# Two 32-tile up projections: each product as two 64-row halves in two PSUM banks, summed at eviction

## The chip, the cores and the metric

One core of a Trainium2 chip runs the whole program. The metric is the device time of one execution in microseconds (us). The kernel before took 1264.12 us (median of three runs, 1262.39 to 1265.3). TensorE (PE) multiplies, VectorE (DVE) and ScalarE (ACT) do elementwise work, GpSimd (POOL) sums squares for the norms, and SyncE (SP) issues the weight transfers.

## The reference, cut to what matters

Two blocks of two layers each run over one sequence: the first on 272 tokens (16 meta tokens and 256 real ones), the second on the 256 real ones, with a width of 1024. The change touches only the MLP of the second block, which stands in it twice:

```python
def rms_norm_2(x, g):
    x32 = x.astype(jnp.float32)
    y = x32 * lax.rsqrt(jnp.mean(x32 * x32, axis=-1, keepdims=True) + EPS)
    return y.astype(x.dtype) * g

def sq_relu_mlp(h, w_up, w_down):
    return jnp.square(jax.nn.relu(h @ w_up)) @ w_down

x = x + sq_relu_mlp(rms_norm_2(x, ln_mlp[i]), mlp_w_up[i], mlp_w_down[i])
```

w_up is 1024 x 4096 and w_down is 4096 x 1024, in float32.

## The kernel before

Everything is kept transposed: features lie on the 128 partitions and tokens in the free dimension. A linear layer is a list of output tiles of 128 features; `mlp_up0` and `mlp_up1` have 32 tiles each, with 8 chunks of 128 inputs per tile. Every tile has one piece of weights, 128 x 1024 float32 (512 KB).

To get near float32 accuracy at the rate of float32r (fp32r in the profile), each operand is split into a rounded high part and a low rest, and each chunk takes three products, `w_hi*x_hi`, `w_hi*x_lo` and `w_lo*x_hi` (L314, L315, L316), all summed in one PSUM bank. A tile of an up projection is thus 24 products, each a load of 128 x 128 weights (PEld) and a matmul of 256 columns (PE), and the two up projections are 2 x 32 x 24 = 1536 products.

A piece of weights goes through a ring of four slots. SP loads it into `raw` (L2555); ACT writes `w_hi` (`act_round`, L261), three pieces ahead of the tile that it serves, and waits before it until TensorE has let go of the slot, which is when the tile before ends; DVE writes `w_lo` (`dve_rest`, L270); TensorE waits on `lo_ready` for it (L304).

The eviction of an up tile in `dve_mlp` is one instruction on DVE, which reads the bank, cuts at zero and multiplies by `rstd` (L2160, into `vr`). ACT squares it twice in `act_mlp` (L2181 into `av`, L2183 into `m_hi`), and DVE writes `m_lo` a tile later (L2151). The accumulators rotate over four banks, `bank[(tile0 + t) % 4]`, so TensorE may begin tile t when tile t-4 is evicted (L300). Each engine's program is written out by hand, one loop pass for four tiles.

The norm's weight is multiplied into x before the projection, and `rstd` follows at the eviction. So tile 0 starts without it: after tile 0 TensorE sums the squares over the partitions with one float32 product (`norm_sum`, L327), ACT takes the root (L369, with a table load) and DVE the reciprocal (L376, `dve_rstd`), before the first eviction.

Other places split rows already: in `pair_scores` (L1597) two attention heads lie on partitions 0 to 63 and 64 to 127, and their score products, plain float32 with 64 rows of weights, alternate between the two halves and write to two banks. A float32 product is recorded as two instructions (two passes), a float32r product as one.

Of the kernel before, what the change touches and what calls it, by code (L numbers as in the profile page):

```python
# [9 lines left out]
ALU = mybir.AluOpType  # L10
ACT = mybir.ActivationFunctionType
# [3 lines left out]
P = 128  # L15
# [3 lines left out]
SEQ = 256  # L19
T = META + SEQ  # L20
DFF = 2816
DFF2 = 4096
# [24 lines left out]
RING = 4  # L47
# [54 lines left out]
def build(nc, x_t, weights, params_d, consts_d, rel_scratch, out_t):  # L102
    ctx = ExitStack()
    with ctx:
        sems = {}

        def S(name):
            if name not in sems:
                sems[name] = ctx.enter_context(nc.semaphore(name))
            return sems[name]  # L110
# [21 lines left out]
        w_hi = sb("w_hi", [P, RING, SLOT], F32R)  # L132
        w_lo = sb("w_lo", [P, RING, SLOT], F32R)
# [7 lines left out]
        rstd = sb("rstd", [P, T])  # L141
# [5 lines left out]
        cb = sb("cb", [P, 2, T])  # L147
        sg = sb("sg", [P, 2, T])
        vr = sb("vr", [P, 2, T])
# [38 lines left out]
        lo_ready = S("lo_ready")  # L188
        piece_used = S("piece_used")
        evac_done = S("evac_done")  # L190
# [28 lines left out]
        SECOND = set(name for name, *_ in LINEARS[8:])  # L219

        LAG = 2

        def cols(name, t=0):

            if name == "swa_out" or (name == "up1" and t % 2 == 0):
                return META - LAG, SEQ + LAG
            return (META, SEQ) if name in SECOND or name in ("up1", "down1") else (0, T)

        def inputs(name, c, t=0):

            a, n = cols(name, t)
            if name in NORMS:
                return x_hi[:, c, a:a + n], x_lo[:, c, a:a + n]
            if name in ("down0", "down1"):
                return a_hi[:, c, a:a + n], a_lo[:, c, a:a + n]
            if name in ("mlp_down0", "mlp_down1"):
                return m_hi[:, c, :], m_lo[:, c, :]
            if name == "dsa_k":
                c += 2
            return y_hi[:, c, a:a + n], y_lo[:, c, a:a + n]  # L240
# [33 lines left out]
        def wait_tile(eng, lin, t, i=0, step=0):  # L274

            if lin.per_piece > 1 and t % lin.per_piece < lin.per_piece - 1:
                inner = PART0[lin.name] + t // lin.per_piece * (lin.per_piece - 1) + t % lin.per_piece + 1
                eng.wait_ge(S("part_done"), inner)
                return
            pieces = (t // lin.per_piece + 1) * lin.per_tile  # L280
            eng.wait_ge(piece_used, lin.piece0 + pieces + i * (step * lin.per_tile // lin.per_piece))

        def tile_bank(lin, t):
            if lin is LIN["mix_in"] and t >= Q0:
                return bank[t % 2]
            if lin in (LIN["swa_in"], LIN["moba_in"]):
                return bank[(lin.tile0 + t) % 2]
            return bank[(lin.tile0 + t) % BANKS]

        def pe_tile(pe, lin, t, i=0, step=0, ready=None, part=None):  # L290


            a, n = cols(lin.name, t)
            out = tile_bank(lin, t)[:, 0:n]
            part = part or (0, lin.chunks)
            if part[0] == 0 and lin.tile0 + t >= BANKS:

                two = lin in (LIN["swa_in"], LIN["moba_in"]) or (lin is LIN["mix_in"] and t >= Q0)
                behind = 2 if two else BANKS
                pe.wait_ge(evac_done, lin.tile0 + t - behind + 1 + i * step)  # L300
            for q in range(lin.per_tile):
                g = lin.piece0 + t // lin.per_piece * lin.per_tile + q
                slot = g % RING
                pe.wait_ge(lo_ready, g + 1 + i * (step * lin.per_tile // lin.per_piece))  # L304
                k = lin.chunks // lin.per_tile
                for c in range(max(0, part[0] - q * k), min(k, part[1] - q * k)):
                    w0 = (t % lin.per_piece * k + c) * P
                    whi, wlo = w_hi[:, slot, w0:w0 + P], w_lo[:, slot, w0:w0 + P]
                    chunk = q * k + c
                    if ready is not None:  # L310
                        ready(chunk)
                    xh, xl = inputs(lin.name, chunk, t)
                    end = chunk == lin.chunks - 1
                    nc.tensor.matmul(out, whi, xh, start=(chunk == 0), stop=False)  # L314
                    nc.tensor.matmul(out, whi, xl, start=False, stop=False)  # L315
                    mm = nc.tensor.matmul(out, wlo, xh, start=False, stop=end)  # L316
                if t % lin.per_piece == lin.per_piece - 1 and part[0] < (q + 1) * k <= part[1]:
                    mm.then_inc(piece_used, 1)
                elif lin.per_piece > 1 and t % lin.per_piece < lin.per_piece - 1:
                    mm.then_inc(S("part_done"), 1)  # L320
# [1825 lines left out]
        def dve_mlp(dve, name):  # L2146
            lin = LIN[name]

            def low(t, i):
                dve.wait_ge(a_hi_ready, ACT0[name] + t + 1 + 4 * i)  # L2150
                nc.vector.tensor_tensor(m_lo[:, t + 4 * i, :], av[:, t % 2, 0:SEQ],  # L2151
                                        m_hi[:, t + 4 * i, :].bitcast(F32),
                                        ALU.subtract).then_inc(a_lo_ready, 1)

            def slot(t, i):
                dve_rest(dve, lin.piece0 + t + AHEAD, i, 4)
                if t == 0:
                    dve_rstd(dve, name)
                wait_tile(dve, lin, t, i, 4)
                nc.vector.scalar_tensor_tensor(out=vr[:, t % 2, 0:SEQ], in0=tile_bank(lin, t)[:, 0:SEQ],  # L2160
                                               scalar=0.0, in1=rstd[:, 0:SEQ], op0=ALU.max,
                                               op1=ALU.mult).then_inc(evac_done, 1)
                if t:
                    low(t - 1, i)

            mlp_rounds(dve, lin, slot)
            low(lin.tiles - 1, 0)

        def act_mlp(act, name):
            lin = LIN[name]  # L2170

            def slot(t, i):
                act_round(act, lin.piece0 + t + AHEAD, i, 4)
                if t == 0:
                    act_std(act, name)
                else:
                    squares(t - 1, i)

            def squares(t, i):
                act.wait_ge(evac_done, lin.tile0 + t + 1 + 4 * i)  # L2180
                nc.scalar.activation(av[:, t % 2, 0:SEQ], vr[:, t % 2, 0:SEQ],  # L2181
                                     ACT.Square).then_inc(S("mlp_sq"), 1)
                nc.scalar.activation(m_hi[:, t + 4 * i, :], vr[:, t % 2, 0:SEQ],  # L2183
                                     ACT.Square).then_inc(a_hi_ready, 1)

            mlp_rounds(act, lin, slot)
            squares(lin.tiles - 1, 0)
# [621 lines left out]
```

## Time and profile before

| What | Value |
|---|---|
| median of three runs | 1264.12 us (1262.39 to 1265.3) |
| span of the profiled execution | 1260.5 us |
| TensorE matmul busy | 1232.7 us (98%) |
| VectorE busy | 877.4 us (70%) |
| ScalarE busy | 674.4 us (54%) |
| first up projection, tiles 1 to 31 | from 792.6 to 881.3 us of the span |
| second up projection, tiles 1 to 31 | from 1071.7 to 1160.4 us |

The span covers the program's own instructions; 3.6 us lie around it in the median. In a timeline row the first number is the start and the second the duration. The duration of a matmul is modelled and runs past the start of the next one, so the pace of TensorE is read from one start to the next and not from durations or from its busy share. PEld are its weight loads. "<-" in brackets names what ended an idle time.

### The profile page before, as it was taken

Reading aid. Unit: us, or ns where it says so; the run is one execution under the profiler, and the core shown is the slowest. Engines: PE = TensorE matmul, PEld = TensorE weight load, DVE = VectorE, ACT = ScalarE, POOL = GpSimd, SP = SyncE. Lnnn points to the kernel's source line nnn. Section 1 sums busy time; section 2 is a strip of 40 time slices with the busy share of each in tenths; the row PEclk is TensorE's granted clock in tenths of the full one; section 3 lists DMA queues with packets and bytes.
Section 4 is the critical chain, followed back from the end, with each engine's and each line's share of the span. In section 5 each row is a group of like instructions: output and inputs, shape, how many; then the busy total and the mean of one; then the engine's idle time right before and its main releaser. Section 6 shows DMA issues by size and latency. Waiting matters only on the chain.

```text
span 1260.5 us, 27678 instructions
## 1 busy us (share of the span) xinstructions
PE 1232.7 (98%) x10504; PEld 1198.0 (95%) x10504; DVE 877.4 (70%) x1614; ACT 674.4 (54%) x1212; POOL 181.8 (14%) x203
## 2 busy tenths in 40 slices
PE   7999999999999989999999999999999999999997
PEld 7889999999999879999999999999999979999997
DVE  7687578777555969888756667876455797776443
ACT  7766345555434656555545555655444586655432
POOL 0343150000113324000021004100011105000100
PEclk9999999999999999999999999999999999999999
DMA  7323257665643326655653444655555623655652
GB/s 289 100 86 105 87 158 223 206 192 193 202 152 122 101 87 206 190 184 188 218 175 126 148 151 132 203 184 185 184 185 181 201 85 117 196 187 173 196 184 68
DMA packets 60599, 206.42 MB, mean 164 GB/s; under 512 B 6112, under 2 KB 14560, under 8 KB 60384
## 3 DMA queue, kind: packets, MB, share of 16 engines
q1 hardware_dynamic: 56192, 200.85, 49.7%
q10 hardware_dynamic: 4320, 4.35, 1.1%
q8 instruction: 61, 1.00, 0.3%
q14 instruction: 26, 0.21, 0.1%
HBM read 200.99 MB, written 4.19 MB: 163 GB/s over the span
## 4 chain that ended last, share of the span: by engine, by line
PE 90%; DVE 6%; ACT 2%; issue 1%; DMA 1%; POOL 0%; DVEq 0%; SPq 0%; ACTq 0%
PE bank L314 27%; PE bank L316 27%; PE bank L315 27%; DVE cb L681 1%; DVE w_lo L270 1%; PE bank L1620 1%; PE bank L1597 1%; PE bank L1610 1%; DMA raw<-w_mix_in 1%; ACT w_hi L261 0%; ACT sm_d L1684 0%; DVE sm_d L1638 0%; PE bank L1933 0%; PE bank L1272 0%; PE bank L1266 0%
## 5 line engine op out<-in xcount | busy, mean ns | idle before, releaser
L270 DVE TENSOR_TENSOR w_lo<-raw,w_hi 128x1024 fp32r<-128x1024 f32 (+1 forms) x358 | 457.7, 1280 | 194.4 <-ACT w_hi L261 193.3
L261 ACT ACTIVATE w_hi<-raw 128x1024 fp32r<-128x1024 f32 (+1 forms) x358 | 387.6, 1085 | 287.4 <-PE bank L316 281.4
L314 PE MATMUL bank<-x_hi,w_hi 128*128 128x256 f32 (+2 forms) x1784 | 513.8, 288 | 8.4 <-DVE x_lo L390 7.7
L316 PE MATMUL bank<-x_hi,w_lo 128*128 128x256 f32 (+2 forms) x1784 | 507.8, 285 | 0.0
L315 PE MATMUL bank<-x_lo,w_hi 128*128 128x256 f32 (+2 forms) x1784 | 507.6, 285 | 0.0
L314 PEld LDWEIGHTS bank<-x_hi,w_hi 128*128 128x128 f32 x1784 | 337.4, 189 | 10.7 <-DVE w_lo L270 7.7
L316 PEld LDWEIGHTS bank<-x_hi,w_lo 128*128 128x128 f32 x1784 | 337.5, 189 | 0.0
L315 PEld LDWEIGHTS bank<-x_lo,w_hi 128*128 128x128 f32 x1784 | 336.7, 189 | 0.4
L314 PE MATMUL bank<-m_hi,w_hi 128*128 128x256 f32 x512 | 144.1, 281 | 0.0
L315 PE MATMUL bank<-m_lo,w_hi 128*128 128x256 f32 x512 | 144.1, 281 | 0.0
L316 PE MATMUL bank<-m_hi,w_lo 128*128 128x256 f32 x512 | 144.1, 281 | 0.0
L404 POOL TENSOR_TENSOR acc<-h 128x272 f32<-128x272 f32 x8 | 8.8, 1098 | 663.8 <-DVE h L438 663.8
L314 PE MATMUL bank<-a_hi,w_hi 128*128 128x272 f32 (+1 forms) x352 | 100.1, 284 | 0.0
L316 PE MATMUL bank<-a_hi,w_lo 128*128 128x272 f32 (+1 forms) x352 | 99.9, 284 | 0.0
L315 PE MATMUL bank<-a_lo,w_hi 128*128 128x272 f32 (+1 forms) x352 | 99.8, 284 | 0.0
L316 PEld LDWEIGHTS bank<-m_hi,w_lo 128*128 128x128 f32 x512 | 96.4, 188 | 0.0
L315 PEld LDWEIGHTS bank<-m_lo,w_hi 128*128 128x128 f32 x512 | 96.4, 188 | 0.0
L314 PEld LDWEIGHTS bank<-m_hi,w_hi 128*128 128x128 f32 x512 | 96.4, 188 | 0.0
L406 POOL TENSOR_TENSOR sq<-h 128x272 f32<-128x272 f32 x55 | 58.9, 1072 | 227.3 <-DVE h L438 225.8
L385 ACT ACTIVATE x_hi<-h,prm 128x272 fp32r<-128x272 f32 x64 | 32.7, 522 | 103.0 <-DVE h L438 103.0
L314 PE MATMUL bank<-y_hi,w_hi 128*128 128x256 f32 (+2 forms) x296 | 86.1, 291 | 1.5 <-DVE w_lo L270 1.0
L315 PE MATMUL bank<-y_lo,w_hi 128*128 128x256 f32 (+2 forms) x296 | 84.3, 285 | 0.0
(328 smaller groups left out, 1697.1 us busy)
## 6 DMA issues: line engine op xcount, KB each, us to landing
raw<-w_up SPq DMA_DIRECT2D x88, 512.0 KB, 4.3
raw<-w_mlp_up SPq DMA_DIRECT2D x64, 512.0 KB, 4.3
raw<-w_mlp_down SPq DMA_DIRECT2D x64, 512.0 KB, 3.5
raw<-w_down SPq DMA_DIRECT2D x32, 704.0 KB, 4.1
raw<-w_mix_in SPq DMA_DIRECT2D x29, 512.0 KB, 4.1
raw<-w_moba_in SPq DMA_DIRECT2D x24, 512.0 KB, 4.2
raw<-w_swa_in SPq DMA_DIRECT2D x12, 512.0 KB, 3.3
raw<-w_mix_out SPq DMA_DIRECT2D x8, 512.0 KB, 3.3
```

The source lines that it names most:

```text
L261: nc.scalar.activation(w_hi[:, slot, 0:WIDTHS[g]], raw[:, slot, 0:WIDTHS[g]], ACT.Copy).then_inc(hi_ready, 1)
L270: nc.vector.tensor_tensor(w_lo[:, slot, 0:WIDTHS[g]], raw[:, slot, 0:WIDTHS[g]], w_hi[:, slot, 0:WIDTHS[g]].bitcast(F32), ALU.subtract).th ...
L314: nc.tensor.matmul(out, whi, xh, start=(chunk == 0), stop=False)
L315: nc.tensor.matmul(out, whi, xl, start=False, stop=False)
L316: mm = nc.tensor.matmul(out, wlo, xh, start=False, stop=end)
L385: nc.scalar.activation(x_hi[:, c, :], h[:, c, :], ACT.Copy, scale=norm_w(name, c)).then_inc(x_hi_ready, 1)
L404: ins = nc.gpsimd.tensor_tensor(acc[:], h[:, c, :], h[:, c, :], ALU.mult)
L406: pool_link(pool, nc.gpsimd.tensor_tensor(sq[:], h[:, c, :], h[:, c, :], ALU.mult))
L681: nc.vector.scalar_tensor_tensor(out=cb[:, u % 2, :], in0=g[:, tap:tap + T], scalar=dn_w(tap, u), in1=cb[:, u % 2, :], op0=ALU.mult, op1=A ...
L1597: mm = nc.tensor.matmul(at.score_bank(2 * p + j)[:, c0:c0 + w], at.q(p, r, g), at.k(p, r, g), start=g == 1 or not at.masked, stop=not at.m ...
L1610: tr = nc.tensor.transpose(TURN_BANKS[j][:, dst:dst + P], at.slot(u)[:, c:c + P], ident)
L1620: mm = nc.tensor.matmul(at.out(p)[r, q0:q0 + w], at.v(p, j, chunk), at.pt[:, p % 2, j, src:src + w], start=(chunk == 0), stop=(chunk == 1 ...
```

## The change

`HALVED` names the two up projections, and `pe_tile` hands them to a new function. Each of the 24 products of a tile becomes two, of rows 0 to 63 and of rows 64 to 127, issued one after the other. The lower rows sum into `bank[2 + t % 2]`, the upper ones into `bank[5 + t % 2]`, so each tile has two accumulators and there are two sets of them; TensorE waits at tile t for the eviction of tile t-2. The eviction becomes three steps: ACT copies the upper bank to `cb`, DVE adds it to the lower bank into `sg` (this frees the banks), and, after `m_lo` of the tile before, DVE does the cut and the scaling out of `sg`. ACT's squares wait on that last step through a new semaphore.

```diff
--- before.py
+++ after.py
@@ -219,6 +219,8 @@
         SECOND = set(name for name, *_ in LINEARS[8:])
 
         LAG = 2
+        HALVED = {"mlp_up0": 0, "mlp_up1": DFF2 // P}
+        ROW_HALVES = (slice(0, 64), slice(64, 128))
 
         def cols(name, t=0):
 
@@ -285,11 +287,42 @@
                 return bank[t % 2]
             if lin in (LIN["swa_in"], LIN["moba_in"]):
                 return bank[(lin.tile0 + t) % 2]
+            if lin.name in HALVED:
+                return bank[2 + t % 2]
             return bank[(lin.tile0 + t) % BANKS]
 
+        def upper_bank(t):
+
+            return bank[5 + t % 2]
+
+        def pe_tile_halved(pe, lin, t, i=0, step=0, ready=None):
+
+            n = SEQ
+            outs = (tile_bank(lin, t)[:, 0:n], upper_bank(t)[:, 0:n])
+            pe.wait_ge(evac_done, lin.tile0 + t - 1 + i * step)
+            g = lin.piece0 + t
+            slot = g % RING
+            pe.wait_ge(lo_ready, g + 1 + i * step)
+            for c in range(lin.chunks):
+                if ready is not None:
+                    ready(c)
+                xh, xl = inputs(lin.name, c, t)
+                whi, wlo = w_hi[:, slot, c * P:(c + 1) * P], w_lo[:, slot, c * P:(c + 1) * P]
+                first, last = c == 0, c == lin.chunks - 1
+                for r, out in zip(ROW_HALVES, outs):
+                    nc.tensor.matmul(out, whi[r, :], xh[r, :], start=first, stop=False)
+                for r, out in zip(ROW_HALVES, outs):
+                    nc.tensor.matmul(out, whi[r, :], xl[r, :], start=False, stop=False)
+                for r, out in zip(ROW_HALVES, outs):
+                    mm = nc.tensor.matmul(out, wlo[r, :], xh[r, :], start=False, stop=last)
+            mm.then_inc(piece_used, 1)
+
         def pe_tile(pe, lin, t, i=0, step=0, ready=None, part=None):
 
 
+            if lin.name in HALVED:
+                pe_tile_halved(pe, lin, t, i, step, ready)
+                return
             a, n = cols(lin.name, t)
             out = tile_bank(lin, t)[:, 0:n]
             part = part or (0, lin.chunks)
@@ -2157,11 +2190,15 @@
                 if t == 0:
                     dve_rstd(dve, name)
                 wait_tile(dve, lin, t, i, 4)
-                nc.vector.scalar_tensor_tensor(out=vr[:, t % 2, 0:SEQ], in0=tile_bank(lin, t)[:, 0:SEQ],
-                                               scalar=0.0, in1=rstd[:, 0:SEQ], op0=ALU.max,
-                                               op1=ALU.mult).then_inc(evac_done, 1)
+                dve.wait_ge(S("upper_copied"), HALVED[name] + t + 1 + 4 * i)
+                nc.vector.tensor_tensor(sg[:, t % 2, 0:SEQ], tile_bank(lin, t)[:, 0:SEQ], cb[:, t % 2, 0:SEQ],
+                                        ALU.add).then_inc(evac_done, 1)
                 if t:
                     low(t - 1, i)
+                dve.wait_ge(evac_done, lin.tile0 + t + 1 + 4 * i)
+                nc.vector.scalar_tensor_tensor(out=vr[:, t % 2, 0:SEQ], in0=sg[:, t % 2, 0:SEQ],
+                                               scalar=0.0, in1=rstd[:, 0:SEQ], op0=ALU.max,
+                                               op1=ALU.mult).then_inc(S("up_scaled"), 1)
 
             mlp_rounds(dve, lin, slot)
             low(lin.tiles - 1, 0)
@@ -2175,9 +2212,12 @@
                     act_std(act, name)
                 else:
                     squares(t - 1, i)
+                wait_tile(act, lin, t, i, 4)
+                nc.scalar.activation(cb[:, t % 2, 0:SEQ], upper_bank(t)[:, 0:SEQ],
+                                     ACT.Copy).then_inc(S("upper_copied"), 1)
 
             def squares(t, i):
-                act.wait_ge(evac_done, lin.tile0 + t + 1 + 4 * i)
+                act.wait_ge(S("up_scaled"), HALVED[name] + t + 1 + 4 * i)
                 nc.scalar.activation(av[:, t % 2, 0:SEQ], vr[:, t % 2, 0:SEQ],
                                      ACT.Square).then_inc(S("mlp_sq"), 1)
                 nc.scalar.activation(m_hi[:, t + 4 * i, :], vr[:, t % 2, 0:SEQ],
```

## Rows read from the trace of the kernel before

**Rows 1.** The page: busy time by engine; the chain that ended last, by engine

```profile
PE 1232.7 (98%) x10504; PEld 1198.0 (95%) x10504; DVE 877.4 (70%) x1614; ACT 674.4 (54%) x1212; POOL 181.8 (14%) x203
...
PE 90%; DVE 6%; ACT 2%; issue 1%; DMA 1%; POOL 0%; DVEq 0%; SPq 0%; ACTq 0%
```

**Rows 2.** Windows of both up projections: length, busy (count) by engine, clock, DMA, GB/s

```profile
792.60:883.00 90.40, 90.40 (x762) 90.27 (x762) 65.71 (x98) 54.15 (x98) 0.03 (x1) 1.00 0.59 190
1071.70:1162.30 90.60, 90.60 (x766) 90.50 (x765) 65.95 (x98) 54.37 (x98) 0.08 (x1) 1.00 0.60 189
```

**Rows 3.** Timeline of TensorE (start us, us), one weight load between two products

```profile
801.38 0.28 PE L314 MATMUL bank<-x_hi,w_hi 128*128 128x256 f32 x1
801.50 0.28 PE L315 MATMUL bank<-x_lo,w_hi 128*128 128x256 f32 x1
...
801.39 0.19 PEld L315 LDWEIGHTS bank<-x_lo,w_hi 128*128 128x128 f32 x1
```

**Rows 4.** Timeline of ACT, then DVE, a steady tile of the first up projection

```profile
804.78 1.06 ACT L261 ACTIVATE w_hi<-raw 128x1024 fp32r<-128x1024 f32 x1 [1.17 <-PE bank L316]
...
806.05 0.40 ACT L2183 ACTIVATE m_hi<-vr 128x256 f32 x1
807.62 1.06 ACT L261 ACTIVATE w_hi<-raw 128x1024 fp32r<-128x1024 f32 x1 [1.17 <-PE bank L316]
...
804.78 0.42 DVE L2160 SCALAR_TENSOR_TENSOR vr<-bank,rstd 128x256 f32<-128x256 f32 x1 [0.52 <-PE bank L316]
805.12 0.42 DVE L2151 TENSOR_TENSOR m_lo<-av,m_hi 128x256 f32 x1
805.87 1.23 DVE L270 TENSOR_TENSOR w_lo<-raw,w_hi 128x1024 fp32r<-128x1024 f32 x1 [0.34 <-ACT w_hi L261]
```

**Rows 5.** Timeline of TensorE, two float32r products with 512 columns

```profile
1016.41 0.39 PE L2456 MATMUL bank<-w_lo,y_hi 128*128 128x512 f32 x1
1016.64 0.39 PE L2454 MATMUL bank<-w_hi,y_hi 128*128 128x512 f32 x1
```

**Rows 6.** TensorE around one `pair_scores`: timeline, then its forms by line

```profile
684.38 0.28 PE L316 MATMUL bank<-x_hi,w_lo 128*128 128x256 f32 x1
684.59 0.92 PE L1597 MATMUL bank<-qm 64*128 64x256 f32 x8
685.44 0.44 PE L2108 MATMUL bank<-cst,qm 128*128 128x128 f32 x2
...
L1597 PE MATMUL bank<-qm x8: 269/324/480, 740.6 to 741.2; 64*128 64x256 f32 x4, 64*128 64x128 f32 x4
```

**Rows 7.** Pieces of the chain: float32 products with all 128 rows, back to back

```profile
46.22 1.48 PE bank L1266 x6
47.70 1.78 PE bank L1272 x16
```

**Rows 8.** Start of both up projections: timeline of PE, DVE and ACT

```profile
792.40 0.28 PE L316 MATMUL bank<-x_hi,w_lo 128*128 128x256 f32 x1
...
793.34 0.28 PE L315 MATMUL bank<-x_lo,w_hi 128*128 128x256 f32 x1
...
794.77 1.74 DVE L376 RECIPROCAL rstd<-std 128x256 f32<-128x256 f32 x1
796.54 0.42 DVE L2160 SCALAR_TENSOR_TENSOR vr<-bank,rstd 128x256 f32<-128x256 f32 x1
...
797.00 0.42 ACT L2181 ACTIVATE av<-vr 128x256 f32<-128x256 f32 x1 [2.16 <-DVE vr L2160]
...
801.94 1.06 ACT L261 ACTIVATE w_hi<-raw 128x1024 fp32r<-128x1024 f32 x1 [0.91 <-PE bank L316]
...
1075.69 0.42 DVE L2160 SCALAR_TENSOR_TENSOR vr<-bank,rstd 128x256 f32<-128x256 f32 x1
...
1081.05 1.06 ACT L261 ACTIVATE w_hi<-raw 128x1024 fp32r<-128x1024 f32 x1 [0.87 <-PE bank L316]
```

**Rows 9.** The page's DMA issues: count, KB each, us to landing

```profile
raw<-w_mlp_up SPq DMA_DIRECT2D x64, 512.0 KB, 4.3
```

## Prediction

> **What bounds the kernel now.** I read the page first: TensorE is busy 98% of the span, and the chain that ended last runs over it for 90% [rows 1]. A busy share says little of TensorE, because modelled matmul ends overlap, so the second view is the windows of the two up projections. Their columns are PE, PEld, DVE, ACT, POOL: TensorE and its weight loads fill both stretches, DVE works 65.7 of 90.4 us and ACT 54.2, the granted clock is 1.00 (the 2.4 GHz level) and the DMA engines are busy for 0.59 [rows 2]. Third, the timeline of a steady tile gives the pace: ACT starts the next piece whenever a tile ends, at 804.78 and at 807.62, so a tile takes 2.84 us, and a product 2.84/24 = 118.3 ns [rows 4]. The reader should see there that ACT and DVE both wait for TensorE each tile (1.17 and 0.52 us) and never the other way. Both up projections are bound by 1536 products at 118.3 ns, 181.7 us of the span. The time moves with this pace, or with a wait of TensorE, and with nothing else.
>
> What is in the 118.3 ns? 256 columns at 2.4 GHz are 106.7 ns, so 11.6 ns come on top. The next weight load starts 0.01 us after a product starts and the next product 0.12 us after it [rows 3], so loads already lie under the product before. With 512 columns (213.3 ns) the step is 0.23 us, some 17 ns on top by rounded rows [rows 5]: the extra does not vanish when the load has twice the time to finish, so it is not the load's length that is exposed but a cost of each float32r product.
>
> **Products and loads, split.** The change adds 1536 matmuls and 1536 loads (10504 matmul records become about 12040) and takes no column away: each half still streams 256 columns, and in the row groups 0 to 63 and 64 to 127 every group still has 24 products to stream for a tile. Before, one instruction did that for both groups. So even if the halves run wholly side by side, a pair needs the 106.7 ns of a whole product. There is no gain in the split as such; it can only lie in the 11.6 ns.
>
> Do the halves run side by side? `pair_scores` shows it for plain float32. It has eight 64-row passes, four of 256 and four of 128 columns. A full-row float32 pass of 128 columns takes 1.78/16 = 111.3 ns, 0.87 ns a column [rows 7]. One after the other the eight would take (4x256 + 4x128) x 0.87 = 1.34 us; side by side 0.67 us. The next operation starts 0.85 us after the first [rows 6]. Below 1.34, so they overlap, with 0.18 us of filling and draining left. No row shows float32r with 64 rows. The bounds for a pair are therefore: below, 106.7 ns (the extra gone); above, 2 x 118.3 = 236.6 ns (no overlap). I take 118.3, unchanged, because the nearest rows, the float32 halves, show neither gain nor loss against float32 with all rows beyond the fill: 0.67 us is made with the full-row price, and the 0.18 left is a single fill and drain. Each nanosecond of this term is worth 1.54 us.
>
> The Trainium skill speaks against the change here. "TensorE: Matmul & The Clock Gate", in the table "Why this matters for your kernels", says that a matmul with few rows takes as long as one with 128, and that the gain of row tiles is only their running at once; with all 128 rows in use before, its gain would be nothing, as in my sum. The same page, Part 3, "The mechanism", says that a weight load overlaps matmuls in flight only when its row group differs. That would favour the change, but before it would make a product of some 107 + 107 ns, and the trace does not agree: loads of the same rows overlap, at 118.3 ns.
>
> **Changes of shape.** Going into halves and out again has a price. Into `pair_scores` the step is 0.21 us (684.38 to 684.59) instead of 0.12, and inside it are the 0.18 us named above: 0.27 us for in and out [rows 6]. An up projection goes into halves at tile 0 and out at the down projection, and out and in once more around `norm_sum`. Around that one 0.94 us pass from the product at 792.40 to the one at 793.34 [rows 8], against 0.12 + 2 x 256 x 0.87 ns + 0.12 = 0.68 us: 0.26 us are paid already for the change between float32r and float32, and the change of shape may fall into that. So 0.27 to 0.54 us for each projection, 0.5 to 1.1 us in all; I take 0.8, the middle. The skill's "TensorEngine Tiling (Array Packing)", "Key Properties", says that a change of tiling mode drains TensorE; the rows agree, at about 0.14 us each.
>
> **Two sets of accumulators in place of four banks.** Tile 2 now waits for the eviction of tile 0, which sits behind the reciprocal on DVE. ACT saw tile 3 end at 801.94, so tile 1 ended 5.68 us earlier, at 796.26. The reciprocal ends at 796.51 and the first DVE eviction runs from 796.54 to 796.96 [rows 8]. The new add takes its place (0.42 us, taken from that row), so TensorE waits 0.70 us. In the second projection tile 1 ends at 1081.05 - 5.68 = 1075.37 and the eviction at 1075.69 + 0.42 = 1076.11: 0.74 us. Its restart is not covered by a product before; I add one unhidden start, about 0.13 us, half of the 0.26 above. Together 0.70 + 0.74 + 2 x 0.13 = 1.7 us. ACT's copy of tile 0 is hidden: ACT stands idle for 2.16 us before its first square [rows 8]. Behind the waiting add on DVE are the scaling of tile 0 and the low part of piece 4, due only at tile 4, 5.7 us later.
>
> In the steady state nothing waits. Counted from the end of a tile: ACT copies for 0.40 (the price of its other 256-column steps), rounds the next piece for 1.06 and squares twice for 0.80, 2.26 of 2.84 us. DVE has 3 x 0.42 + 1.23 = 2.49 us [rows 4]. In order: copy to 0.40; add to 0.85, which frees the banks 2.0 us before TensorE wants them; `m_lo` and scaling to 1.7; squares to 2.5; `w_lo` from 1.7 to 2.95, and the next add is not due before 2.84 + 0.43. DVE keeps 0.3 us a tile. If that cover went, a tile would cost what DVE lacks. A weight slot in `raw` is freed 2.95 us after a tile's end instead of 2.32 (805.87 + 1.23 - 804.78) [rows 4]; a transfer lands in 4.3 us [rows 9], so at 7.3, and ACT wants it at 4 x 2.84 = 11.4. Hidden. The last tile's `m_lo`, some 0.9 us later, is wanted by the last chunk of the first down tile, 96 products behind. Hidden.
>
> **Sum.** The span of 1260.5 us and 3.6 us around it make 1264.1 us, the median. Pace 0, waits at tile 2 +1.7, changes of shape +0.8: 1266.6 us.
>
> **Rivals.** (B) The extra shrinks. A pair whose halves have their own loads and starts could hide the 11.6 ns of one half under the other. For it: the cost is per instruction and not per column [rows 3, 5], and full-row float32 passes of 106.7 ns take 111.3, 4.6 on top [rows 7]. Against it: each row group still has its own 24 exchanges in sequence. At 111.3 ns the gain is 7.0 x 1.536 = 10.8 us: 1264.1 - 10.8 + 2.5 = 1255.8 us; at the floor of 106.7, 1248.8. It decides for faster once the pair falls below 115.1 ns, where it pays the 2.5 us and another 2.5. A tile at 111.3 takes 2.67 us, still above DVE's 2.49.
>
> (C) Float32r halves don't run at once, so the change doesn't do what it says: 1536 x 118.3 ns more, 1266.6 + 181.7 = 1448.3 us. Against it stand the float32 halves [rows 6]; for it, that those passes stream a column in 0.87 ns and float32r in about half of that, so two float32r halves would write the banks at twice the rate that any row shows.
>
> (D) The halves overlap, but the extra grows, since two instructions pay it instead of one and share the way to the array: half of 11.6 ns more gives +8.9, 1275.5 us; all of it +17.8, 1284.4 us.
>
> **How the numbers follow.** Forecast, pace within 1.5 ns of before and so 1264.5 to 1269 us: 0.45. B: 0.25. D: 0.15. C: 0.11. Something else late, such as DVE with its 0.3 us a tile: 0.04. A measurement tells about 0.2% here, 2.5 us, so faster is below 1261.6 and slower above 1266.6, on which the forecast lies: I give its 0.45 half to each. Faster: 0.22 of B. Same: 0.22 and 0.03 of B, 0.25. Slower: 0.23 + 0.15 + 0.11 + 0.04 = 0.53. The range takes in B down to 109.5 ns (1253) and most of D (1282), and leaves out C and the ends.
>
> **What would show it.** Starts of matmuls in pairs a few nanoseconds apart, and a pair each 118 ns, so 2.84 us between the evictions; if 2.67, B; if about 5.7, C. A wait of about 0.8 us of TensorE on the eviction of tile 0, once in each projection. DVE busy some 27 us more and ACT 26 us more in all, with no wait of TensorE on them later. The forecast is wrong if the pace moves by over 1.5 ns, or if a weight piece or an eviction comes late in the steady tiles.

## The result: 1266.49 us against 1263.22, ratio 1.0019

The changed kernel takes 1266.49 us (median of 12 runs), the kernel before 1263.22 us (12 runs): a ratio of 1.0019 with a 95% interval of 1.0012 to 1.0027, some 2.4 us slower (1.5 to 3.4); the two medians taken by themselves lie 3.3 us apart. The forecast was 1266.6 us from 1264.1, 2.5 us slower.

The page of the profile after, in the form of [rows 1]:

```profile
span 1263.5 us, 31052 instructions
...
PE 1236.8 (98%) x12040; PEld 1200.3 (95%) x12040; DVE 894.4 (71%) x1678; ACT 700.0 (55%) x1276; POOL 182.6 (14%) x203
...
PE 87%; DVE 8%; ACT 2%; issue 1%; DMA 1%; POOL 0%; DVEq 0%; SPq 0%; ACTq 0%
```

TensorE has 12040 matmul records, 1536 more, and is still most of the chain, 87% in place of 90%; DVE has 8% in place of 6%. DVE is busy 17.0 us more, ACT 25.6 us.

The windows of the two up projections, which answer to [rows 2] (PE, PEld, DVE, ACT, POOL, clock, DMA share, GB/s):

```profile
792.60:883.00 90.40, 89.88 (x1505) 89.07 (x1501) 73.74 (x126) 65.97 (x127) 0.55 (x1) 1.00 0.58 188
1071.70:1162.30 90.60, 90.23 (x1514) 89.56 (x1512) 74.12 (x128) 66.74 (x127) 1.66 (x3) 1.00 0.57 187
```

Twice as many TensorE instructions lie in the same time and the clock is unchanged; only TensorE now has small holes, 90.40 - 89.88 and 90.60 - 90.23 us. A steady tile, ACT and then DVE, which answers to [rows 4]:

```profile
806.38 0.39 ACT L2216 ACTIVATE cb<-bank 128x256 f32<-128x256 f32 x1 [0.49 <-PE bank L317]
...
809.22 0.39 ACT L2216 ACTIVATE cb<-bank 128x256 f32<-128x256 f32 x1 [0.57 <-PE bank L317]
...
806.79 0.43 DVE L2194 TENSOR_TENSOR sg<-bank,cb 128x256 f32<-128x256 f32 x1 [0.54 <-ACT cb L2216]
...
807.47 0.42 DVE L2199 SCALAR_TENSOR_TENSOR vr<-sg,rstd 128x256 f32<-128x256 f32 x1
...
809.63 0.43 DVE L2194 TENSOR_TENSOR sg<-bank,cb 128x256 f32<-128x256 f32 x1 [0.61 <-ACT cb L2216]
```

From one copy of ACT to the next, 806.38 to 809.22, it is 2.84 us, as before. ACT still waits 0.57 us for TensorE and DVE 0.61 us for ACT's copy; neither makes TensorE wait. The products themselves, two halves in each row (x2):

```profile
830.07 0.28 PE L315 MATMUL bank<-x_lo,w_hi 64*128 64x256 f32 x2
830.19 0.28 PE L317 MATMUL bank<-x_hi,w_lo 64*128 64x256 f32 x2
```

Where TensorE loses time are four kinds of places, here in the order of the first projection, in which only tile 2's wait has a releaser:

```profile
790.08 0.28 PE L349 MATMUL bank<-y_hi,w_lo 128*128 128x256 f32 x1
790.29 0.39 PE L313 MATMUL bank<-x_hi,w_hi 64*128 64x256 f32 x2
790.51 0.28 PE L315 MATMUL bank<-x_lo,w_hi 64*128 64x256 f32 x2
...
793.11 0.28 PE L317 MATMUL bank<-x_hi,w_lo 64*128 64x256 f32 x2
793.32 0.70 PE L360 MATMUL bank<-acc,cst 128*128 128x256 f32 x2
793.95 0.39 PE L313 MATMUL bank<-x_hi,w_hi 64*128 64x256 f32 x2
794.17 0.28 PE L315 MATMUL bank<-x_lo,w_hi 64*128 64x256 f32 x2
...
796.74 0.28 PE L317 MATMUL bank<-x_hi,w_lo 64*128 64x256 f32 x2
797.54 0.39 PE L313 MATMUL bank<-x_hi,w_hi 64*128 64x256 f32 x2 [0.52 <-DVE sg L2194]
797.77 0.28 PE L315 MATMUL bank<-x_lo,w_hi 64*128 64x256 f32 x2
...
882.73 0.28 PE L317 MATMUL bank<-x_hi,w_lo 64*128 64x256 f32 x2
882.94 0.38 PE L347 MATMUL bank<-m_hi,w_hi 128*128 128x256 f32 x1
883.16 0.28 PE L348 MATMUL bank<-m_lo,w_hi 128*128 128x256 f32 x1
```

A step of 0.12 is normal. Going into halves takes 0.21 + 0.22 (790.08 to 790.51), 0.20 too much. From the last pair of tile 0 to the second of tile 1, around `norm_sum`, it is 1.06 us, where [rows 8] have 0.94. Tile 2 waits for DVE's add: 0.80 + 0.23, 0.79 too much. Going back to whole products takes 0.21 + 0.22, 0.19 too much.

To compare stages I take a stretch that begins before the projection and ends after it: from the start of DVE's last add of the layer before to the start of its first add of the down projection. All kernels below are read so (starts on DVE in us; "more" is against before):

| Kernel | first projection | second projection | more, both |
|---|---|---|---|
| before | 790.19 to 892.85: 102.66 | 1069.34 to 1171.96: 102.62 | |
| changed | 790.71 to 894.62: 103.91 | 1071.08 to 1174.94: 103.86 | +2.49 |
| e1, third pair of banks | 793.64 to 896.77: 103.13 | 1073.19 to 1176.49: 103.30 | +1.15 |
| e2, two banks, whole products | 790.35 to 894.07: 103.72 | 1071.22 to 1174.93: 103.71 | +2.15 |
| e5, halves by chunk | 790.30 to 894.21: 103.91 | 1070.68 to 1174.55: 103.87 | +2.50 |
| e6, 512 columns | 793.48 to 894.69: 101.21 | 1071.15 to 1172.38: 101.23 | -2.84 |

Most of the other differences between spans (0.52 us of the changed kernel's 3.0) lie ahead of the first of these stretches: single executions differ there by up to 3.5 us (before against e1) with the same instructions, so a span alone tells nothing about 1 us.

### The profile page after: what moved, and what is told of

The parts are those of the page before. It is cut to its first block, busy times and chain, and to the rows that moved or that the text cites. A ratio compares the mean times of both kernels' runs of the same rounds, so it can differ in the third digit from the quotient of the medians.

```text
span 1263.5 us, 31052 instructions
## 1 busy us (share of the span) xinstructions
PE 1236.8 (98%) x12040; PEld 1200.3 (95%) x12040; DVE 894.4 (71%) x1678; ACT 700.0 (55%) x1276; POOL 182.6 (14%) x203
## 4 chain that ended last, share of the span: by engine, by line
PE 87%; DVE 8%; ACT 2%; issue 1%; DMA 1%; POOL 0%; DVEq 0%; SPq 0%; ACTq 0%
PE bank L347 22%; PE bank L349 21%; PE bank L348 21%; PE bank L313 5%; PE bank L317 5%; PE bank L315 5%; DVE w_lo L272 3%; PE bank L1653 1%; DVE x_lo L423 1%; PE bank L1630 1%; PE bank L1643 1%; DMA raw<-w_mix_in 1%; DVE cb L714 1%; DVE rstd L409 1%; ACT w_hi L263 1%
## 5 line engine op out<-in xcount | busy, mean ns | idle before, releaser
L347 PE MATMUL bank<-x_hi,w_hi 128*128 128x272 f32 (+2 forms) x1272 | 371.0, 292 | 8.3 <-DVE x_lo L423 8.3
L349 PE MATMUL bank<-x_hi,w_lo 128*128 128x272 f32 (+2 forms) x1272 | 364.3, 286 | 0.0
L348 PE MATMUL bank<-x_lo,w_hi 128*128 128x272 f32 (+2 forms) x1272 | 363.8, 286 | 0.0
L347 PEld LDWEIGHTS bank<-x_hi,w_hi 128*128 128x128 f32 x1272 | 241.2, 190 | 10.7 <-DVE w_lo L272 8.3
L349 PEld LDWEIGHTS bank<-x_hi,w_lo 128*128 128x128 f32 x1272 | 241.1, 190 | 0.0
L313 PE MATMUL bank<-x_hi,w_hi 64*128 64x256 f32 x1024 | 143.9, 278 | 0.9 <-DVE sg L2194 0.9
L315 PE MATMUL bank<-x_lo,w_hi 64*128 64x256 f32 x1024 | 144.2, 278 | 0.0
L317 PE MATMUL bank<-x_hi,w_lo 64*128 64x256 f32 x1024 | 143.9, 278 | 0.0
L313 PEld LDWEIGHTS bank<-x_hi,w_hi 64*128 64x128 f32 x1024 | 96.7, 185 | 2.2 <-DVE sg L2194 1.3
L317 PEld LDWEIGHTS bank<-x_hi,w_lo 64*128 64x128 f32 x1024 | 96.9, 186 | 0.0
```

The lines of the kernel that those rows point to most:

```text
L313: nc.tensor.matmul(out, whi[r, :], xh[r, :], start=first, stop=False)
L315: nc.tensor.matmul(out, whi[r, :], xl[r, :], start=False, stop=False)
L317: mm = nc.tensor.matmul(out, wlo[r, :], xh[r, :], start=False, stop=last)
```

## Experiments

### The two waits and the changes of shape, one without the other

e1 gives tile 2 a pair of banks of its own, which leaves the changes of shape alone; e2 brings only the two banks to the kernel before.

```diff
# e1, on the changed kernel
             if lin.name in HALVED:
-                return bank[2 + t % 2]
+                return bank[1] if t == 2 else bank[2 + t % 2]
...
-            return bank[5 + t % 2]
+            return bank[7] if t == 2 else bank[5 + t % 2]
...
-            pe.wait_ge(evac_done, lin.tile0 + t - 1 + i * step)
+            pe.wait_ge(evac_done, lin.tile0 + t - (2 if t == 2 else 1) + i * step)
# e2, on the kernel before
+            if lin.name in ("mlp_up0", "mlp_up1"):
+                return bank[2 + t % 2]
             return bank[(lin.tile0 + t) % BANKS]
...
-                two = lin in (LIN["swa_in"], LIN["moba_in"]) or ...
+                two = lin in (LIN["swa_in"], LIN["moba_in"], LIN["mlp_up0"], LIN["mlp_up1"]) or ...
```

> The changed kernel with a third pair of banks (1 and 7) for tile 2 of each up projection, so that tile 2 no longer waits for the eviction of tile 0. Theory: the changed kernel loses 1.43 us to these two waits (steps of 803 and 649 ns and their restarts, against 118.3) and about 1.0 us to the changes of shape, and nothing to the pace. So no wait of TensorE on DVE is left at tile 2, the time is 1.4 us below the changed kernel's and about 1.0 us (0.08%) above the one before. Rival, the longer eviction on ACT and DVE is what costs: the time stays with the changed kernel, and a wait turns up at another tile, tile 3 at the latest.

> The kernel before, whole products and the one-step eviction, with only the accumulators of the two up projections cut to two banks (2 and 3). Theory: this alone brings the wait at tile 2 back, 0.70 + 0.74 us by the rows of before and 1.43 us as measured in the changed kernel, so 1.4 us above the kernel before, a step of 0.65 to 0.8 us at the start of tile 2, and a pace of 118.3 ns elsewhere. Rival, the wait needs the longer chain of copy and add: the time is that of the kernel before, within 0.3 us.

e1 took 1265.7 us against 1263.86, ratio 1.0016 (1.0007 to 1.0025); e2 1264.94 us, ratio 1.0009 (1.0000 to 1.0018). That is 2.0 us more for e1 (0.9 to 3.2) and 1.1 for e2 (0 to 2.3). The times alone don't part the two, nor e1 from the changed kernel; what parts them are the stages of one profiled execution each, which agree between the two projections. The waits of the first projection's stretch of e1, those of DVE and ACT shortened to the two largest (engine line waited for: us in total, times, longest):

```profile
DVE sg L2194 <- ACT cb L2216: 16.3, 28, 0.6
ACT cb L2216 <- PE bank L317: 15.7, 28, 0.6
...
PEld bank L313 <- issue: 0.3, 1, 0.3
```

TensorE has only the last line, which is the change of shape; there is none of it on DVE. So the changes of shape alone cost 1.15 us in the two stages. In e2 tile 2 begins so (TensorE):

```profile
796.08 0.28 PE L318 MATMUL bank<-x_hi,w_lo 128*128 128x256 f32 x1
797.19 0.38 PE L316 MATMUL bank<-x_hi,w_hi 128*128 128x256 f32 x1 [0.82 <-DVE vr L2162]
797.41 0.28 PE L317 MATMUL bank<-x_lo,w_hi 128*128 128x256 f32 x1
```

1.11 us to the next product and 0.22 to the one behind it, 1.09 too much, and the same in the second projection (stages +1.06 and +1.09): 2.15 us for the waits alone, with the old eviction, so the longer chain of copy and add is not needed for them. The rival of e1 and the rival of e2 fall. Of e2's theory the kind is right, but not the size: a step of 0.65 to 0.8 us was expected and 1.1 came.

1.15 and 2.15 make 3.3, and together they cost 2.5. In the changed kernel the steps at tile 2 are shorter, 0.80 and 0.65 us in place of 1.1. The reason stands in DVE's timeline, here of the changed kernel, from its last add of the layer before to the first eviction:

```profile
790.71 0.41 DVE L471 TENSOR_TENSOR h<-bank,h 128x256 f32<-128x256 f32 x1
...
792.44 2.93 DVE L272 TENSOR_TENSOR w_lo<-raw,w_hi 128x1024 fp32r<-128x1024 f32 x2
795.29 1.74 DVE L409 RECIPROCAL rstd<-std 128x256 f32<-128x256 f32 x1
797.07 0.42 DVE L2194 TENSOR_TENSOR sg<-bank,cb 128x256 f32<-128x256 f32 x1
```

DVE has no idle time there. The root of ACT was done at 794.54, but DVE was in `w_lo` until 795.29. So the eviction of tile 0 comes at a fixed time behind that add, 6.36 us in the changed kernel and in e2 (790.35 to 796.71), 6.35 before (790.19 to 796.54), whatever TensorE does meanwhile. What TensorE loses ahead of tile 2, 0.20 us into the halves and 0.12 around `norm_sum` (0.28 in the second projection), doesn't move the eviction and only shortens the wait for it: 0.20 + 0.12 + 0.20 + 0.28 is the 0.8 us between 3.3 and 2.5. Whether the wait would shrink if DVE took the reciprocal before the second `w_lo` was not tried.

### What one half costs

e3 leaves out all products of rows 64 to 127, e4 keeps all but turns the loops, so that the 24 lower halves of a tile come first and the 24 upper ones after them. e5 is between: three lower, then three upper, in each chunk.

```diff
# e3, for each of the three products
-                for r, out in zip(ROW_HALVES, outs):
+                for r, out in zip(ROW_HALVES[:1], outs):
# e4
-            for c in range(lin.chunks):
-                ...
-                for r, out in zip(ROW_HALVES, outs):
+            for r, out in zip(ROW_HALVES, outs):
+                for c in range(lin.chunks):
+                    ...
# e5
-                for r, out in zip(ROW_HALVES, outs):
-                    nc.tensor.matmul(out, whi[r, :], xh[r, :], start=first, stop=False)
-                for r, out in zip(ROW_HALVES, outs):
-                    nc.tensor.matmul(out, whi[r, :], xl[r, :], start=False, stop=False)
-                for r, out in zip(ROW_HALVES, outs):
-                    mm = nc.tensor.matmul(out, wlo[r, :], xh[r, :], start=False, stop=last)
+                for r, out in zip(ROW_HALVES, outs):
+                    nc.tensor.matmul(out, whi[r, :], xh[r, :], start=first, stop=False)
+                    nc.tensor.matmul(out, whi[r, :], xl[r, :], start=False, stop=False)
+                    mm = nc.tensor.matmul(out, wlo[r, :], xh[r, :], start=False, stop=last)
```

> The changed kernel without the products of rows 64 to 127 of the up projections, so half of their sums is left out and the outputs are not the reference's. It asks what one 64-row product costs by itself. Theory, a row group needs 256 columns and the 11.6 ns whatever the other does: the pace stays at 118.3 ns a product and the time at the changed kernel's, within 0.5 us, for half of the work. Rival, the two halves share something and a pair costs more than one of them: a lone half then goes at under 118.3 ns; at 106.7 ns (no extra) the time is 17.8 us lower, at half a pair's 59 ns 90 us lower.

> The changed kernel with the order of a tile's halves changed: all 24 lower ones, then all 24 upper ones, instead of lower and upper in turn. Theory, the halves run at once only if the next ones in the program's order belong to different row groups: each half takes 118.3 ns by itself, a tile 5.68 us, and the time rises by 1536 x 118.3 ns = 182 us to about 1448 us (less what TensorE can pull ahead at the turn from lower to upper, at most some 2 us a tile). Rival, TensorE finds the other row group's products by itself whatever the order: the time stays at 1266 us.

> The changed kernel with the halves turned over less often: in each chunk the three lower products, then the three upper ones. With 24 lower and then 24 upper ones a tile took 4.90 us, 42 steps of 117 ns instead of 24, so six pairs ran at once, three at each change of half. Theory: TensorE starts the next instruction in program order as soon as its row group is free, and looks ahead over about three products; with three and three every product finds its partner, the step stays 118.3 ns for two halves, the time 1266 us within 1 us, and the starts of the two groups drift apart by up to three products. Rival, only neighbours in the program run at once: of six products two pair up, five steps of 118.3 ns a chunk instead of three, and the time rises by 121 us.

e3, with half of the work in these layers, took 1406.13 us, ratio 1.1117 (1.1095 to 1.1138). That is no price of a half but of the clock. The stretch with its granted clock (length, PE, PEld, DVE, ACT, POOL, clock, DMA, GB/s), and TensorE in tile 1 and later:

```profile
796.60:800.80 4.20, 3.68 (x30) 3.47 (x30) 4.13 (x6) 1.92 (x4) 0.00 (x0) 1.00 0.62 175
805.00:880.00 75.00, 75.00 (x354) 75.00 (x353) 33.66 (x60) 31.15 (x60) 0.00 (x0) 0.50 0.31 105
...
796.77 0.28 PE L315 MATMUL bank<-x_lo,w_hi 64*128 64x256 f32 x1
...
799.34 0.28 PE L317 MATMUL bank<-x_hi,w_lo 64*128 64x256 f32 x1
...
850.04 0.41 PE L317 MATMUL bank<-x_hi,w_lo 64*128 64x256 f32 x1
850.26 0.41 PE L313 MATMUL bank<-x_hi,w_hi 64*128 64x256 f32 x1
```

Lone halves begin with tile 0; some 8 us later the granted clock goes from 1.00 to 0.50, the 1.2 GHz level, and stays there to the end of the projection, with TensorE recorded as busy in all 75.00 of 75.00 us. A product then takes 0.21 us. Before that, from the second to the last product of tile 1, it is 22 steps in 2.57 us, 117 ns. So at the same clock a lone half costs nearly what a pair costs (118.3), as the theory said, and the rivals with 106.7 and 59 ns fall; the expected time failed by 140 us all the same, because it took the clock for granted.

e4 took 1397.97 us (a single run). TensorE at the turn from one half to the other, and ACT's copies, which mark the tiles:

```profile
830.36 0.39 PE L313 MATMUL bank<-x_hi,w_hi 64*128 64x256 f32 x2
830.59 0.28 PE L314 MATMUL bank<-x_lo,w_hi 64*128 64x256 f32 x2
830.71 0.28 PE L315 MATMUL bank<-x_hi,w_lo 64*128 64x256 f32 x2
830.82 0.27 PE L313 MATMUL bank<-x_hi,w_hi 64*128 64x256 f32 x1
...
831.02 0.38 ACT L2214 ACTIVATE cb<-bank 128x256 f32<-128x256 f32 x1 [2.66 <-PE bank L315]
...
835.92 0.38 ACT L2214 ACTIVATE cb<-bank 128x256 f32<-128x256 f32 x1 [2.63 <-PE bank L315]
```

A tile takes 4.90 us in place of 2.84, 42 steps of 117 ns. The rows with x2 are the overlap: three products at each turn run beside those of the other half, and the rest go alone. The clock was 1.00 here throughout. So the halves do run at once, and only as far as the program's order brings them together; TensorE looked ahead over three products. e5 stayed within that: 1265.4 us (a single run), both stages as in the changed kernel. Its first two products:

```profile
789.88 0.39 PE L313 MATMUL bank<-x_hi,w_hi 64*128 64x256 f32 x2
```

These two L313, lower and upper, start within 0.01 us of each other, although two lower products stand between them in the program; the drift of three products between the row groups that was expected isn't there. For the time it doesn't matter whether the halves alternate by one or by three; longer runs than three, other than the 24 of e4, were not tried.

### When the clock falls

e9b keeps the upper half in one product of three (w_hi*x_hi); e10 takes only lower halves in even tiles and only upper ones in odd tiles.

```diff
# e9b
                 for r, out in zip(ROW_HALVES, outs):
                     nc.tensor.matmul(out, whi[r, :], xh[r, :], start=first, ...)
-                for r, out in zip(ROW_HALVES, outs): ... (xl, then wlo)
+                nc.tensor.matmul(outs[0], whi[0:64, :], xl[0:64, :], start=False, stop=False)
+                mm = nc.tensor.matmul(outs[0], wlo[0:64, :], xh[0:64, :], start=False, stop=last)
# e10, for each of the three products
-                for r, out in zip(ROW_HALVES, outs):
+                for r, out in [(ROW_HALVES[t % 2], outs[t % 2])]:
```

> The changed kernel with the upper half kept only in the first of the three products of a chunk (w_hi*x_hi), so two of three sums over rows 64 to 127 are left out and the outputs are not the reference's. With no upper half at all the granted clock fell to 0.50 for the whole projection, and with lower and upper one after the other (42 steps, 6 of them of two halves) it stayed at 1.00. If the clock follows how much of the array works at a time, two thirds of it here are more than in either: the clock stays at 1.00, a chunk takes at most 355 ns, and the time is that of the changed kernel within 3 us. If it takes a pair in most steps, the clock falls to 0.50 and the time rises by some 140 us.

> The changed kernel with only the lower halves in even tiles and only the upper halves in odd ones, so half of every sum is left out and the outputs are not the reference's. Every step is a lone half, as with the lower halves alone, but both row groups take turns, 24 products each. If the clock fell before because half of the array worked at a time, it falls here too: 0.50 in the projections and a time near 1405 us. If it fell because one row group was idle for long, it stays at 1.00 and the time is 1262 to 1267 us, with a lone half at 116.5 ns (as the lower ones had before their clock fell) against 118.3 for a pair, less what overlaps at the turn of a tile.

e9b took 1266.2 us and e10 1365.22 us, a single run each. Windows of TensorE (length, PE busy, clock, DMA, GB/s), e9b and then e10:

```profile
805.00:880.00 75.00, 75.00 (x849) 1.00 0.55 185
```

```profile
805.00:880.00 75.00, 75.00 (x407) 0.50 0.36 121
```

With one pair in three steps the clock stays, and the time and both stages (103.92 and 103.87 us) are the changed kernel's. With both row groups in turn it falls to 0.50, in the second projection too (1131.32 to 1264.44). So it doesn't take one row group's rest over the whole projection. e10 came to 1365 and not to the 1405 us expected because each tile change gives an overlap of three products, as in e4.

In steady tiles e4 and e10 have the same pattern, three products together at every change of half (e10: 833.34, 833.72 and 833.93) and a change after every 24 products, and yet the clock of e4 stayed. They differ ahead of the fall:

```profile
792.29 0.39 PE L313 MATMUL bank<-x_hi,w_hi 64*128 64x256 f32 x2
```

```profile
798.88 0.38 PE L313 MATMUL bank<-x_hi,w_hi 64*128 64x256 f32 x1 [0.52 <-DVE sg L2194]
```

In e4 (first row) halves ran together already inside tile 0, and again at 798.37 and 800.85, and TensorE had no wait at tile 2. In e10 (second row) no two halves had run together before the clock fell at 800.22: tiles 0 and 1 are parted by `norm_sum`, tiles 1 and 2 by the wait for DVE. e3 had the same wait and no pair at all. The wait alone doesn't do it, since the changed kernel has it as well. Which of the two parts e4 from e10, or whether something else does, is not shown; no run changes one of them alone.

### Whose the 11.7 ns are, and a version that uses them

The changed kernel left untouched what a float32r product costs beyond its columns. e8 reads the same operands as bfloat16, upper two bytes of each value, which makes the sums coarse; e6 and e7 merge the two products that share their weights into one of 512 columns.

```diff
# e8, on the kernel before, up projections only
+                        whi, wlo, xh, xl = (v.bitcast(BF16)[:, 1::2] for v in (whi, wlo, xh, xl))
# e6 and e7, on the kernel before; x_both and m_both hold the high and low parts side by side;
# WIDE names the two up projections in e6, and the two down projections too in e7
+                    if lin.name in WIDE:
+                        both = x_both[:, :, chunk, a:a + n] if lin.name in NORMS else m_both[:, :, chunk, :]
+                        nc.tensor.matmul(tile_bank(lin, t)[:].rearrange("p (g n) -> p g n", g=2), whi, both,
+                                         start=(chunk == 0), stop=False)
+                        mm = nc.tensor.matmul(out, wlo, xh, start=False, stop=end)
+                        continue
# eviction of the up projections as in the changed kernel, the second half of the same bank in place of upper_bank
# e7 alone, eviction of the down projections
+                if name in WIDE:
+                    dve_link(dve, nc.vector.tensor_tensor(h[:, t, a:a + n], tile_bank(lin, t)[:, n:2 * n],
+                                                          h[:, t, a:a + n], ALU.add))
```

> The kernel before, with the operands of the up projections read as bfloat16 (the upper two bytes of each float32), which drops accuracy and makes the sums coarse; the count, the order and the 256 columns stay. It asks whose the 11.7 ns are. Theory: they belong to float32r products at 2.4 GHz; plain float32 passes of 272 columns go at a step of 229 ns, 2.3 above their stream. A bfloat16 product then takes about 109 ns, a tile 2.62 us, and the time is 14 us below before, 1250 us. Rival, every product whose weights are reloaded pays them at this rate: the pace stays at 118.3 ns and the time at 1264 us.

> A version meant to beat both. If a float32r product costs its columns and a fixed 11.7 ns (118.3 ns for 256 columns at 2.4 GHz, 226 to 227 for 512 in the rows of before), fewer and wider products save and halves can't. The two products that share their weights, w_hi*x_hi and w_hi*x_lo, become one of 512 columns into the two halves of one bank, all 128 rows; the third stays. The eviction is that of the changed kernel (ACT copies one half, DVE adds), with four banks. Theory: a chunk takes 226.5 + 118.3 instead of 355 ns, 10 ns less, 512 chunks save 5.2 us, no wait at tile 2 and no change of shape: 1258.5 us, 0.4% below before. Rival, the longer eviction or the doubled reading of one bank costs: the time is before's or more, with TensorE waiting on DVE.

> The same merging in the two down projections of that MLP too (8 tiles of 32 chunks each): one product of 512 columns and one of 256 per chunk; the eviction there becomes two adds on DVE, one after the other. Theory: another 512 chunks save another 5.2 us, less about 0.4 us for each down projection whose last eviction is followed closely by the next layer: 1253.7 us, 0.8% below before. Rival, the eviction of the last tiles delays the next layer by more than is saved: not below the version with the up projections alone.

e8 took 1259.77 us (a single run). Twelve products lie between these two starts of TensorE:

```profile
829.89 0.28 PE L317 MATMUL bank<-x_hi,w_hi 128*128 128x256 bf16 x1
...
831.25 0.28 PE L317 MATMUL bank<-x_hi,w_hi 128*128 128x256 bf16 x1
```

113.3 ns: 6.7 above the columns, not the 2.3 of the theory (which had 1250 us) and not the 11.7 of the rival. Neither holds; a bfloat16 product pays too, and a float32r product pays 5 ns more. The page "TensorE: Matmul & The Clock Gate" of the Trainium skill, "Back-to-back issue gap", gives the gap of an isolated matmul as its columns at 2.4 GHz and 2.5 ns. An estimate by it would be 109.2 ns here; neither 113.3 nor 118.3 agrees, so the measurement decides. Here every product reloads its weights, and e8 reads every second 2-byte element, which may have its part.

e6 took 1261.09 us against 1264.93, ratio 0.9971 (0.9962 to 0.9980); e7 1260.04 us, ratio 0.9961 (0.9946 to 0.9975). Both are below both kernels, by 3.7 and 4.9 us against before, where some 5 and 10 were expected. TensorE in e6, from an L318 to the one four chunks behind it:

```profile
829.68 0.39 PE L318 MATMUL bank<-x_both,w_hi 128*128 128x512 f32 x1
829.91 0.28 PE L320 MATMUL bank<-x_both,w_lo 128*128 128x256 f32 x1
...
831.08 0.40 PE L318 MATMUL bank<-x_both,w_hi 128*128 128x512 f32 x1
```

Four chunks in 1.40 us, and over the stretch from 810 to 870 us a chunk takes 349.1 ns, by first and last start and their count, in place of 355.0: 5.9 less, not 10. Times 512 that is 3.0 us, and the stages show 2.84. The wide product costs 349.1 - 118.3 = 230.8 ns, 17.5 above its 213.3. e7's down projections go from 356.0 to 351.1 ns a chunk, another 2.5 us (5.2 were expected) less the second adds; by the ratios it gains 1.3 us on e6, with intervals that overlap.

## Why the prediction was right, point by point

- **Pace, the term that mattered (0 of 181.7 us): right.** A pair takes what a product took; a tile takes 2.84 us in both, and over 60 us of the steady stretch a chunk took 355.0 ns in both. The reasoning behind it holds as well: each row group has its own 24 products (e3: a lone half, 117 ns), and the halves run at once (e4). B, C and D are out. C would be right only for another order of the same instructions: e4 cost 133 us, the part of 182 that its turns don't overlap.
- **Waits at tile 2 (+1.7): right in kind, too small by itself.** Alone it is 2.15 us (e2). The mis-sized step is the end of tile 1. I took it from ACT's starts (796.26 and 1075.37), but in the same trace TensorE's next product starts at 796.06 and 1075.17, 0.20 us earlier each. That is 0.40 of the 0.45 us that were missing.
- **Changes of shape (+0.8, from 0.5 to 1.1): too small.** Alone they are 1.15 us (e1). Into and out of halves is 0.20 + 0.19 us a projection, against 0.27 from `pair_scores`. The 0.26 us around `norm_sum`, which I read as paid for the change between float32r and float32, were in part a wait of the first projection for POOL's last sum; in the second there was none, and there the changes of shape cost 0.68 us in place of 0.47 (e1).
- **Their sum (+2.5): right, and the last tenths of it are luck.** 2.15 and 1.15 make 3.3; together they are 2.49, because TensorE's losses ahead of tile 2 are spent inside the wait for an eviction that DVE's own queue times. The prediction added the two up as if they lay in sequence, which is 0.8 too much, and had both terms 0.8 too small together. In the changed kernel itself the waits cost some 1.4 us in place of 1.7 and the changes of shape some 1.1 in place of 0.8.
- **The base: partly chance.** The 3.6 us around the span are two things: a run takes 1.8 us more than its span (1265.25 and 1263.5 us for the changed kernel's profiled run), and the profiled execution of the kernel before lay another 1.8 us under the median. Twelve runs put the kernel before at 1263.22 and not at 1264.1, so it is chance that 1266.6 lies within 0.1 us of the measured 1266.49; the difference, 2.5 against 2.4 (1.5 to 3.4), is what can be compared.
- **Steady state and the hidden work: right.** Each tile ACT waits 0.57 us for TensorE and DVE 0.61 us for ACT's copy, where I had 0.3 for DVE: instructions of one engine start up to 0.1 us before the one ahead has ended. No weight piece and no eviction came late after tile 2. DVE's busy time rose by 17.0 us and not 27: the add costs its 0.42, but starts in the tail of other work.
- **Where I misread the rows:** I took the extra for a cost per instruction "and not per column", beside rows that had 11.6 ns at 256 columns and some 17 at 512. e6 says the same, 11.7 and 17.5: it is in part a cost per column. The forecast doesn't hang on it, since the columns of a product stayed.

## What to carry to other kernels

Splitting a product by rows gains nothing where all 128 rows were in use: each half streams the same columns. Ask of any split what it takes away from the longest stream. If products share their weights, joining them along the columns does take something away (6 ns a pair here), for the eviction work that the split needs too. Price a wait from the start of the waiting engine's own next instruction. And ask what times its end: here it was the other engine's own queue, so delays of the waiting engine ahead of the wait cost nothing more, and two terms cost less than their sum.

## What the runs showed of the hardware that I had not expected

- A kernel with half of TensorE's work in these layers ran 142 us longer. The granted clock was 0.50 (1.2 GHz) for 157 us of the first projection and 154 of the second: it fell 8 to 9 us after the lone halves had begun and rose 3.7 to 4.8 us after whole products had come back. The Trainium skill, "TensorE: Matmul & The Clock Gate", Part 1, says that the clock follows how busy TensorE has been. The records here don't show it: from 805 to 880 us they have TensorE busy in 75.00 of 75.00 us in e3 at 0.50 and in e4 at 1.00.
- At the 1.2 GHz level a lone half took 213.3 ns for 256 columns, nothing on top, where it took 117 at 2.4 GHz. Whole products do the same in a short stretch of the kernel before whose clock is 0.50: 0.227 us for 272 columns, which is 272 at 1.2 GHz.

```profile
130.53 0.43 PE L316 MATMUL bank<-x_hi,w_lo 128*128 128x272 f32 x1
...
131.21 0.43 PE L316 MATMUL bank<-x_hi,w_lo 128*128 128x272 f32 x1
```

- Two halves start 3 to 4 ns apart when they alternate by one, and 10 ns apart by three. TensorE overlapped the row groups across three products of the program's order (e4, e5).
